# The second half of the first input tile on ScalarE's DMA queue, in a hybrid RG-LRU and HGRN2 block

## The diff under test

SyncE's queue now loads only the first half of tile 0. The second half is issued on ScalarE's queue, behind the norm weights and ahead of the load of ScalarE's first table. It goes to the same place and raises the same semaphore.

```diff
@@ load_x, on SyncE @@
-                    for h in range(2):
+                    for h in range(1 if k == 0 else 2):
                         cs = slice(h * HALF, (h + 1) * HALF)
                         sp.dma_start(stage[k][:, cs], block(xT[k].rearrange("p c -> (p c)"), cs)).then_inc((x_landed, x_late_landed)[h][k], 16)
@@ start of ScalarE's program @@
                 act.dma_start(pnw[:], pnw_d).then_inc(pnw_landed, 16)
+                first_x = xT[0].rearrange("p c -> (p c)")
+                act.dma_start(stage[0][:, HALF:], first_x[P * HALF:].rearrange("(p c) -> p c", p=P)).then_inc(x_late_landed[0], 16)
                 table(LOG_EXP)
```

## What the kernel has to compute

```python
u = rmsnorm(h, pre_norm_w[layer])
p = jnp.einsum('bsd,de->bse', u, w_in[layer])
lru_x, lru_gate, q, f_raw, v, hgrn_gate = jnp.split(p, split_at, axis=-1)
xc = causal_depthwise_conv(lru_x, conv_w[layer], conv_b[layer])
y_lru = rg_lru(xc, ...) * jax.nn.silu(lru_gate)
...
o = hgrn2_chunked(silu(q), 1.0 - f, v, jnp.log(f))
y_hgrn = rmsnorm(o, ...) * jax.nn.silu(hgrn_gate)
y = jnp.einsum('bsm,md->bsd', jnp.concatenate([y_lru, y_hgrn], axis=-1), w_out[layer])
h = h + rmsnorm(y, post_norm_w[layer])
```

## Where the time went without the edit

| | us |
|---|---|
| time, median of 3 runs (lowest, highest) | 410.62 (410.51, 410.64) |
| time of the profiled execution | 410.03 |
| its span in the trace, slowest core (all cores) | 408.3 (407.1 to 408.3) |
| TensorE busy, matmuls | 400.0 (98%) |
| VectorE busy | 237.2 (58%) |
| ScalarE busy | 253.1 (62%) |

### Its profile

One profiled execution on the slowest core, in us unless ns is written; L12 is line 12 of the kernel. 1 busy time (PEld: TensorE's weight loads), 2 busy tenths in 40 slices (PEclk: granted clock), 3 DMA queues, 4 the chain that ended last, 5 costly groups with the idle time before them and its releaser, 6 DMA issues.

```text
span 408.3 us, 4717 instructions; the slowest of 8 cores (407.1 to 408.3 us)
## 1 busy us (share of the span) xinstructions
PE 400.0 (98%) x1918; PEld 334.7 (82%) x1918; DVE 237.2 (58%) x258; ACT 253.1 (62%) x246; POOL 58.9 (14%) x100
## 2 busy tenths in 40 slices
PE   8999999999999999999999999999999999999994
PEld 7887878888888888888888888888888888889883
DVE  3698985398696337546253242561433639488942
ACT  5895758586996288794185761970976307247631
POOL 1011981020121011000511201101110100000000
PEclk9999999999999999999999999999999999999999
DMA  8971959649449665454687996499497318635501
GB/s 199 322 256 59 213 94 208 154 66 288 158 67 217 181 154 118 140 103 90 220 153 219 244 208 214 122 218 258 130 205 193 66 39 273 226 121 167 143 0 51
DMA packets 11685, 66.94 MB, mean 164 GB/s; under 512 B 1680, under 2 KB 2192, under 8 KB 5392
## 3 DMA queue, kind: packets, MB, share of 16 engines
q0 software_dynamic: 7488, 50.33, 51.1%
q1 hardware_dynamic: 4032, 16.30, 13.0%
q10 hardware_dynamic: 144, 0.00, 0.0%
HBM read 66.11 MB, written 0.52 MB: 163 GB/s over the span
## 4 chain that ended last, share of the span: by engine, by line
PE 85%; DVE 5%; DMA 5%; issue 2%; ACT 1%; SPq 1%; DVEq 0%; POOL 0%
PE prod L1394 32%; PE prod L1406 21%; PE mix L1460 11%; PE mix L1406 8%; PE prod L1588 4%; DMA gwl<-gates 3%; DMA I<-xT 2%; DVE H L1091 2%; PE prod L1485 2%; PE mix L1485 2%; PE mix L1476 1%; PE mix L1498 1%; DVE WOl L1248 1%; PE prod L1346 1%; PE mix L1469 1%
## 5 line engine op out<-in xcount | busy, mean ns | idle before, releaser
L1394 PE MATMUL prod<-xh,hi 128*128 128x512 f32 x208 | 81.5, 392 | 0.0
L1394 PE MATMUL prod<-xh,lo 128*128 128x512 f32 x208 | 81.0, 390 | 0.0
L1394 PE MATMUL prod<-xl,hi 128*128 128x512 f32 x208 | 81.0, 389 | 0.0
L595 ACT ACTIVATE lo<-hi 128x2048 fp32r<-128x2048 f32 x22 | 41.4, 1904 | 20.8 <-DMA hi<-pairs 20.8
L1406 PE MATMUL prod<-hi,xh 128*128 128x512 f32 x128 | 50.5, 394 | 0.0
L1406 PE MATMUL prod<-lo,xh 128*128 128x512 f32 x128 | 49.9, 390 | 0.0
L1406 PE MATMUL prod<-hi,xl 128*128 128x512 f32 x128 | 49.8, 389 | 0.0
L1394 PEld LDWEIGHTS prod<-xh,lo 128*128 128x128 f32 x208 | 39.0, 188 | 8.2
L1394 PEld LDWEIGHTS prod<-xl,hi 128*128 128x128 f32 x208 | 39.1, 188 | 7.9
L1394 PEld LDWEIGHTS prod<-xh,hi 128*128 128x128 f32 x208 | 39.1, 188 | 7.9
L580 ACT ACT_TABLE_LOAD x27 | 34.6, 1283 | 1.7 <-PEq L1680 1.2
(11 more groups left out here) (246 smaller groups left out, 744.5 us busy)
## 6 DMA issues: line engine op xcount, KB each, us to landing
hi<-pairs POOLq DMA_DIRECT2D x22, 1024.0 KB, 7.2
lo<-pairs POOLq DMA_DIRECT2D x22, 1024.0 KB, 10.5
WO<-w_out SPq DMA_DIRECT2D x3, 2048.0 KB, 10.1
gwh<-gates POOLq DMA_DIRECT2D x4, 512.0 KB, 7.7
gwl<-gates POOLq DMA_DIRECT2D x4, 512.0 KB, 5.8
WO<-w_out SPq DMA_DIRECT2D x2, 1024.0 KB, 8.8
XC<-xT SPq DMA_DIRECT2D x3, 512.0 KB, 14.0
R<-xT SPq DMA_DIRECT2D x4, 256.0 KB, 5.7
```

The lines of the kernel that those rows point to most:

```text
L595: A(lo[i][:], hi[i][:], ACT.Copy, scale=-1.0).then_inc(minus_high, 1)
L1394: ins = M(product(g)[:, half * HALF:(half + 1) * HALF], w[:, i % 2, k], u[:, half, k], start=(first and k == 0), stop=(last and k == KD - 1))
```

## Expected

The prediction took TensorE, busy for 98% of the span, to bound the kernel. A 0.9 us later first product less a closed 0.4 us wait gave +0.5 us, 411.1 us, with a range of 410.2 to 412.2 us.

## On the chip

New time over old: 1.0077, so slower.

The change made the kernel slower: 413.49 us (median of 6 runs, 412.64 to 413.86) against 410.32 us for the kernel before (median of 6, 409.48 to 410.64). The ratio is 1.0077, with a 95% interval of 1.0062 to 1.0091. The profiled execution took 412.64 us, the mildest of the six.

The account below looks back on a forecast made before the run.

Parts of the forecast that it names:

- TensorE's first product sets the rest, and no later wait absorbs its delay: TensorE's start: products run almost without a gap once started, so the net +0.5 us reaches the end unabsorbed.
- The halves share the engines, and the first comes later: First input tile: both halves share the 16 DMA engines, so with fair sharing the first half comes later.
- The delay is 0.9 us, and 1.9 us at the most: First half tile: lands 0.9 us later, delaying TensorE's first product; up to 1.9 us if the second is served wholly before.
- its 1.9 us between the two halves: Transfers before the change: first half came at 5.29 us, second at 7.18 us, 1.9 us for the second.
- the sum: Whole kernel: 0.9 us later first product less the closed 0.4 us wait gives +0.5 us, 411.1 us.
- The 0.4 us wait for the sum of squares: TensorE before its first ones-product: the third tile and its chain stay, so the 0.4 us wait closes.
- the 0.7 us wait for the gate weights: Low part of the first gate weights: issued behind TensorE's last first product, so the 0.7 us wait moves along.
- The table load slips at no cost: ScalarE's table load: slips by 0.45 us, free because ScalarE then idles until 3.90 us.
- The other side: Start: two queues move more bytes, first half keeps its time, third tile lands 0.45 us earlier, 0.4 us wait goes: 410.2 us.

## Afterwards

### Why the prediction was wrong

The change moved the second half of the first input tile from SyncE's queue to ScalarE's. I forecast 411.1 us, within 410.2 to 412.2 us, and gave a loss of over 0.2% a chance of 0.38; measured were 413.49 us against 410.32 us.

**The main cause.** TensorE can't start its products before the first half tile has landed. With the two halves issued at the same moment on two queues, the DMA engines serve them mixed, and on one core of each pair of neighbours the first half lands 5.3 to 6.6 us after its issue, where the latest core before took 4.0 us. TensorE starts up to 2.6 us later than the slowest core before. On the three cores where it idled 2.5 to 3.0 us it was then granted half its clock for a time, which costs 1.4 to 1.6 us more. The time is that of the slowest of eight cores, so these cores set it. With the warm-up matmuls lengthened so that TensorE did not idle and the clock did not fall, the changed kernel took 412.05 us instead of 413.49 us; with only an eighth of the second half on the second queue it took 410.25 us, no slower than the kernel before.

Point by point:

- *TensorE's first product sets the rest, and no later wait absorbs its delay.* The first half is right, the second is not. With the start put off by 1.7 to 2.9 us by a longer warm-up alone, the kernel before went from 410.57 to 411.90 us, only 1.3 us more: the stretch to the product of ones shrank from 28.9 to 29.6 us to 28.7 us, and the wait for the gate weights went.
- *The halves share the engines, and the first comes later.* Right in kind. The packets of both queues start mixed on all cores, and with the second half issued a microsecond later the first landed 2.8 to 4.4 us after its issue, against 3.4 to 6.6 us.
- *The delay is 0.9 us, and 1.9 us at the most.* This is the step that failed: the term was right in kind and too small. I took the transfers of one core as if they were those of all, and its 1.9 us between the two halves as a bound, though over the eight cores of the same trace ScalarE's copies of the two halves start 1.7 to 3.3 us apart. From issue to landing the first half took 3.0 to 4.0 us before and 3.4 to 6.6 us after: 1.4 us more on the mean of eight cores, 2.5 us more on the slowest, and 3.3 us on core 1 against itself. On the early core of each pair it took 0.7 us more on the mean, close to my 0.9 us; on the late one 2.0 us more. On core 1 a pause in the transfers added to it: 1.0 us long and behind the last packet of the first half before, 0.65 us long and in the midst of its packets after.
- *Nothing was said of the clock.* This is a term that the sum left at nothing. The sum counted an idle microsecond of TensorE as one microsecond, but on the three cores that idled 2.5 to 3.0 us the clock then fell to 1.2 GHz. The Trainium skill's page "TensorE: Matmul & The Clock Gate", Part 1, says that the throttled clock is the default state and that activity releases it; the trace agrees in that the clock fell only where TensorE had idled longest, with a granted clock of 0.57 from 9 to 13 us on core 1 and of 1.00 on core 3, which had idled 1.4 us.
- *The 0.4 us wait for the sum of squares gives its part back, the 0.7 us wait for the gate weights does not.* The first is right on core 1. The second is wrong: on core 1, now the slowest, neither wait is left, and before only core 5 had the wait for the gate weights at all. From the product of ones to the end, the slowest core took 373.0 us before and 371.9 us after; 0.7 us of that is this wait, and the other 0.4 us belongs to no wait that the trace shows.
- *The table load slips at no cost.* Right: ScalarE still waited 0.55 us for the first weights behind it.

With the numbers of the slowest cores the sum would have read: start 6.15 to 8.74 us, +2.6; stretch to the product of ones 29.2 to 30.3 us, +1.1 (1.5 for the clock, less the 0.4 us wait); rest -1.1; in all +2.6 us, which is the difference of the spans, 410.9 - 408.3. The medians differ by 3.2 us, since the profiled execution was the mildest.

This sum does not fit every run. In two of the other five the slowest core (411.7 and 411.4 us) has a mean granted clock of 0.998, as high as cores whose clock never fell near the start, where the three cores that fell in the trace have 0.992 and 0.993. Four of 48 cores are such cases. With the longer warm-up none of 40 cores of the changed kernel is over 410.6 us. No trace was kept of these executions, so what held these four cores up, if not the clock, is not shown.

**The other side had something in it.** Where the packets went well, the change did help: cores 0, 2 and 6 ended at 406.5 to 406.9 us, where they had ended at 407.2 to 408.1 us. Over the six runs, 12 of 48 core spans are under 407.2 us, against 12 of 120 in 15 runs of the kernel before; but 22 of 48 are over 409.5 us, against 2 of 120.

**Still open:** why the transfers pause at 4 to 5 us, and how much the pause counts (core 6 of the kernel before had 0.75 us of it after 40 packets, and its first half still landed in 3.9 us). Which cores come late is open in part: it is one core of each pair of neighbours, which suggests that the two hold each other up, so that the neighbour's second half may count as much as a core's own. No run was made on either question.

### What to carry to other kernels

In this kernel a second DMA queue did not bring a second transfer in beside the first at no cost: on all eight cores the first half then landed only 0.2 to 0.8 us ahead of the second, where it had been ahead by 1.9 to 3.4 us. Keep what is needed first and what is needed next in one queue, in that order, and use the second queue for small things. When the time is that of the slowest of several cores, price a change of the first transfers by the worst core of the trace and not by one core or their mean, look at the cores in pairs, and count what an idle TensorE pays afterwards at half clock.

### What the runs showed of the hardware

- A DMA issue does not wait for a table load that stands ahead of it on ScalarE: the table load ran from 1.25 to 2.53 us, and the issue behind it in the program began at 1.28 us. A wait on a semaphore ahead of it did delay the issue, to 2.27 us.
- TensorE kept its full clock through 1.4 us of idling (core 3 of the changed kernel) and lost it after 2.5, 2.6 and 3.0 us (cores 7, 1 and 5). With the second half issued late it kept it through 1.9 us (cores 1 and 2) and lost it after 1.8 us (core 7, which had also idled 0.8 us before its first product), so idle time alone does not tell the two apart. At a mean granted clock of 0.57 it ran 12 matmuls in 4 us instead of 19.
- The same 256 KB transfer, at the same place in the program, landed 3.4 to 6.6 us after its issue on the eight cores of one execution. Without the second half beside it, it had taken 3.0 to 4.0 us.
- The two cores of a neighbouring pair do not get their first transfers alike: 0.7 to 0.8 us apart in the kernel before, 1.6 to 3.1 us apart in the changed one, in all eight pairs of the two traces.
